# Down products of a two-layer decoder: 25 instead of 18 units of seven products, with tables for the work beside them

### What does this kernel compute?

```python
def swiglu(h, w_gate, w_up, w_down):
    return (jax.nn.silu(h @ w_gate) * (h @ w_up)) @ w_down

for i in range(DEPTH):
    ...
    x = x + mixed
    h = rmsnorm(x, ffn_norm[i])
    x = x + swiglu(h, ffn_w_gate[i], ffn_w_up[i], ffn_w_down[i])
```

### What was edited?

The two passes of the down product have 7 and 5 sevens in layer 0 and 7 and 6 in layer 1, in place of 5 and 4 in both. Each of the 7 new ones takes the place of an eight. Three tables per layer (STAGE_AT, FORM_AT, SUM_AT) say at which half each pair is staged, and each combination and sum is made; before, these followed from the distance to the seven, and high and low part of a staged pair were made at the same half. Staging and forming wait for the place that they overwrite by its exact count (`freed`), not for the half just done. The combinations of the second pass lie in another buffer (`words`, unused then), so that those of the first pass wait only for the accumulator set and those of the second for the last turned hidden words.

```diff
@@ -46,9 +46,26 @@
 STAGE_K = 8
 
 DOWN_PAIRS = 22
-DOWN_SEVENS = ((7, 11, 14, 18, 21), (9, 12, 15, 18))
-DOWN = tuple(tuple("seven" if q in at else "last" if (p, q) == (1, DOWN_PAIRS - 1) else "eight"
-                   for q in range(DOWN_PAIRS)) for p, at in enumerate(DOWN_SEVENS))
+DOWN_SEVENS = (((5, 8, 11, 14, 16, 18, 21), (9, 11, 13, 15, 18)), ((5, 8, 11, 14, 16, 18, 21), (5, 8, 11, 13, 15, 18)))
+STAGE_AT = (((0, 0, 0, 2, 5, 7, 12, 12, 16, 17, 21, 23, 24, 30, 32, 35, 37, 41, 42, 48, 50, 54, 58, 58, 58, 62, 65,
...
+FORM_AT = (((8, 8, 8, 8, 9), (11, 12, 15, 15, 15), (16, 17, 21, 21, 22), (24, 24, 25, 25, 26), (26, 29, 29, 30, 31),
...
+SUM_AT = (((8, 8, 8), (14, 15, 15), (20, 22, 23), (29, 32, 32), (36, 37, 38), (42, 43, 44), (49, 49, 51), (70, 72,
...
+DOWN = tuple(tuple(tuple("seven" if q in at else "last" if (p, q) == (1, DOWN_PAIRS - 1) else "eight"
+                         for q in range(DOWN_PAIRS)) for p, at in enumerate(passes)) for passes in DOWN_SEVENS)
 HIDDEN_MERGE, HIDDEN_WORDS, HIDDEN_LAST = 4, 8, 12
 STAGED = 4
 SECOND_MIX = (0, 1, 2, 4, 5, 6, 7, 9, 11)
@@ -312,7 +330,8 @@
         added_lo = (low_a, low_b)
         xs_sum = [of.rearrange("p (t s) -> p t s", t=2) for of in (sums[:, 0, :], sums[:, 1, :], shared[:, 0, :], hid[:, 0, :])]
         forms = [of.rearrange("p (c q) -> p c q", q=P) for of in (sums[:, 2, :], sums[:, 3, :], shared[:, 1, :], hid[:, 1, :])]
-        down_forms = silu_g[:, 0, :].rearrange("p (c q) -> p c q", q=P)
+        down_forms = [of.rearrange("p (c q) -> p c q", q=P) for of in
+                      (silu_g[:, 0, :], words[:, 0, :, :].rearrange("p m n -> p (m n)").bitcast(F32))]
         oT_hi = sb("oT_hi", [P, KT, SEQ], F32R)
         oT_lo = sb("oT_lo", [P, KT, SEQ], F32R)
         q_nat = sb("q_nat", [P, MT, NB], F32)
@@ -817,15 +829,44 @@
                 def staged_first(p):
                     words_of(p)
                     if p in (18, 19):
-                        (stage_high, stage_low)[p - 18](0)
-
-                starts = [sum(len(PARTS[v]) for v in DOWN[0][:q]) for q in range(DOWN_PAIRS)]
-
-                def down(p, events):
-
-
-                    of, sevens, x0 = DOWN[p], DOWN_SEVENS[p], n.x.c
-                    begin = [sum(len(PARTS[v]) for v in of[:q]) for q in range(DOWN_PAIRS)]
+                        (e.stage_high, e.stage_low)[p - 18](2 * DOWN_PAIRS * layer, n.half.c - 1, layer)
+
+                starts = [[p * sum(len(PARTS[v]) for v in DOWN[layer][0]) + sum(len(PARTS[v]) for v in DOWN[layer][p][:q])
+                           for q in range(DOWN_PAIRS)] for p in range(2)]
+                units = [(p, q) for p in range(2) for q in DOWN_SEVENS[layer][p]]
+                stage_at, form_at, sum_at = STAGE_AT[layer], FORM_AT[layer], SUM_AT[layer]
+
+                def freed(k, base):
+
+
+                    return base - (10, 6, 4, 0)[k] if k < STAGED else base + sum(starts, [])[k - STAGED + 1]
+
+                def jobs(h, base, raw):
+
+
+                    for u, (p, q) in enumerate(units):
+                        for step in range(3):
+                            if form_at[u][step] == h:
+                                e.down_forms(step, p, q, layer)
+                            if sum_at[u][step] == h:
+                                before = starts[units[u - 1][0]][units[u - 1][1]] + len(PARTS["seven"]) if u else 0
+                                make_sums(step, h + AHEAD - before, raw + 2 * (DOWN_PAIRS * p + q) - n.raw.c)
+                        if form_at[u][3] == h:
+                            e.form_high(p)
+                        if form_at[u][4] == h:
+                            e.form_low(p)
+                            n.form.c += 1
+                    for k in range(1, 2 * DOWN_PAIRS):
+                        if stage_at[0][k - 1] == h:
+                            e.stage_high(2 * DOWN_PAIRS * layer + k, freed(k, base), layer)
+                        if stage_at[1][k - 1] == h:
+                            e.stage_low(2 * DOWN_PAIRS * layer + k, None, layer)
+
+                def down(p, events, base, raw):
+
+
+                    of, sevens = DOWN[layer][p], DOWN_SEVENS[layer][p]
+                    begin = [at - starts[p][0] for at in starts[p]]
                     kinds = [kind for v in of for kind in PARTS[v]] + AHEAD * ["pair" if p == 0 else "plain"]
                     for q, what in enumerate(of):
                         for i in range(len(PARTS[what])):
@@ -848,32 +889,17 @@
                             if what == "last" and i == 0:
                                 down_residual(2)
                             events(q, h, h - begin[sevens[-1]] - len(PARTS["seven"]))
-                            following = n.kt.c - DOWN_PAIRS * (2 * layer + p)
-                            stages = what != "seven" and following <= q + 1 + i and p * DOWN_PAIRS + following < 2 * DOWN_PAIRS
-                            if stages:
-                                stage_high(following % DOWN_PAIRS)
-                            for v in sevens:
-                                to = h - begin[v]
-                                if to in (-6, -5, -4):
-                                    e.down_forms(to + 6, v)
-                                if to in (-5, -4, -3):
-                                    since = begin[v] - 2 - max([begin[u] + len(PARTS["seven"]) for u in sevens if u < v], default=0)
-                                    make_sums(to + 5, since, -to - 3)
-                                if to == -3:
-                                    e.form_high()
-                                if to == -2:
-                                    e.form_low()
-                                    n.form.c += 1
-                            if stages:
-                                stage_low(following % DOWN_PAIRS)
+                            jobs(starts[p][0] + h, base, raw)
                         n.taken.c += 1
+                        if what == "seven":
+                            n.unit.c += 1
 
                 def first_pass(q, h, after):
                     if h < 8:
                         mix(h)
                     if h in (2, 4):
                         e.silu(h // 2 - 1)
-                    part = h - starts[q]
+                    part = h - starts[0][q]
                     if part < 2 and q in (HIDDEN_MERGE, HIDDEN_LAST):
                         take_hidden(FB - 2 + (HIDDEN_MERGE, HIDDEN_LAST).index(q), part)
                     if part < 2 and q == HIDDEN_WORDS:
@@ -902,8 +928,9 @@
                 body(FB - 3, LAST_MERGES)
                 joint(range(FIRST_SPOT, len(SPOTS)), staged_first, more=False)
                 n.ups_ahead = False
-                down(0, first_pass)
-                down(1, second_pass)
+                base, raw = n.half.c, n.raw.c - (AHEAD - 1)
+                down(0, first_pass, base, raw)
+                down(1, second_pass, base, raw)
                 if layer == 1:
                     down_residual(3)
 
@@ -1589,17 +1616,17 @@
                     act.wait_ge(half_used, n.half.value(-1))
                     act.activation(shared[:, 0, :], one_g, ACT.Copy).then_inc(one_out, 1)
 
-            def form_high():
+            def form_high(p):
                 n = e.n
                 act.wait_ge(down_formed, n.form.value(1, unit=3))
-                act.activation(form_hi[:, n.form.slot(len(SEVENS)), :, :], down_forms, ACT.Copy).then_inc(down_fhi, 1)
-
-            def stage_high(q):
-
-                n = e.n
-                s = 2 * (n.kt.c % STAGED)
-                act.wait_ge(hT_ready, n.hT.value(unit=2))
-                act.wait_ge(half_used, n.half.value(-1))
+                act.activation(form_hi[:, n.form.slot(len(SEVENS)), :, :], down_forms[p], ACT.Copy).then_inc(down_fhi, 1)
+
+            def stage_high(k, used, layer):
+
+                q = k % DOWN_PAIRS
+                s = 2 * (k % STAGED)
+                act.wait_ge(hT_ready, 2 * (FB * layer + q // 2 + 1))
+                act.wait_ge(half_used, used)
                 act.activation(stage_hi[:, s:s + 2, :], hT[:, 2 * q:2 * q + 2, :], ACT.Copy).then_inc(shi_ready, 1)
 
             e = Steps(begin=begin, first_tiles=first_tiles, second_high=lambda: xT_high(0, 1, None, None),
@@ -1985,39 +2012,40 @@
                                                     op0=ALU.mult, op1=ALU.mult)
                 last.then_inc(acc_free[acc_set], 1)
 
-            def stage_low(q):
-                s = 2 * (e.n.kt.c % STAGED)
-                dve.wait_ge(shi_ready, e.n.kt.value(1))
+            def stage_low(k, used, layer):
+                q = k % DOWN_PAIRS
+                s = 2 * (k % STAGED)
+                dve.wait_ge(shi_ready, k + 1)
                 dve.tensor_tensor(stage_lo[:, s:s + 2, :], hT[:, 2 * q:2 * q + 2, :],
                                   stage_hi[:, s:s + 2, :].bitcast(F32), ALU.subtract).then_inc(slo_ready, 1)
 
-            def make_forms(step, q):
-
-
-                n = e.n
```

(58 more changed lines are left out.)

### What did one profiled run look like?

The page is one execution under the profiler, slowest core; times in us unless marked ns, Lnnn a source line. Parts: engine busy times, 40 slices in busy tenths (PEclk is TensorE's granted clock), DMA queues, the critical chain, the costliest instruction groups (busy, mean ns, idle before and its releaser), DMA issues.

```text
span 2082.6 us, 28699 instructions
## 1 busy us (share of the span) xinstructions
PE 2076.8 (100%) x9673; PEld 1715.1 (82%) x9673; DVE 1728.3 (83%) x2297; ACT 1452.7 (70%) x1972; POOL 100.0 (5%) x79
## 2 busy tenths in 40 slices
PE   9999999999999999999999999999999999999999
PEld 8888888888888888888888888888888888888887
DVE  5776658899999998889767677777999999988888
ACT  6677657677877776656657677666787787777654
POOL 1111000000000000000011101000000000000000
PEclk9999999999999999999999999999999999999999
DMA  8776557787888786665667768676788788876654
GB/s 285 218 224 191 177 167 216 219 260 243 234 256 252 234 230 212 208 210 182 207 212 231 239 210 247 221 225 219 234 242 253 242 234 249 257 224 194 210 195 142
DMA packets 340216, 463.67 MB, mean 223 GB/s; under 512 B 134576, under 2 KB 137360, under 8 KB 340112
## 3 DMA queue, kind: packets, MB, share of 16 engines
q1 hardware_dynamic: 333936, 441.31, 66.2%
q0 software_dynamic: 6080, 20.99, 6.2%
q10 hardware_dynamic: 96, 0.03, 0.0%
HBM read 408.27 MB, written 2.10 MB: 197 GB/s over the span
## 4 chain that ended last, share of the span: by engine, by line
PE 98%; DMA 1%; ACT 1%; DVE 1%; issue 0%; SPq 0%; ACTq 0%; POOLq 0%
PE work L2051 16%; PE work L2053 16%; PE work L2052 16%; PE acc L2051 16%; PE acc L2052 15%; PE acc L2053 15%; PE work L2232 1%; PE work L2270 1%; DMA low_b<-raw 1%; PE work L2182 0%; PE work L2243 0%; ACT w_hi L1320 0%; PE work L2277 0%; DVE w_lo L1622 0%; DMA ident<-in_consts_dram 0%; PE work L2246 0%
## 5 line engine op out<-in xcount | busy, mean ns | idle before, releaser
L1622 DVE TENSOR_TENSOR w_lo<-raw,w_hi 128x1024 fp32r<-128x1024 f32 x716 | 812.0, 1148 | 84.3 <-ACT w_hi L1320 79.1
L1320 ACT ACTIVATE w_hi<-raw 128x1024 fp32r<-128x1024 f32 x716 | 697.5, 995 | 255.5 <-PE work L2053 158.5
L2051 PE MATMUL work<-w_hi,xT_hi 128*128 128x512 f32 x1236 | 481.2, 389 | 0.0
L2053 PE MATMUL work<-w_hi,xT_lo 128*128 128x512 f32 x1236 | 480.9, 389 | 0.0
L2052 PE MATMUL work<-w_lo,xT_hi 128*128 128x512 f32 x1236 | 480.8, 389 | 0.0
L2051 PE MATMUL acc<-w_hi,xT_hi 128*128 128x512 f32 (+1 forms) x898 | 349.7, 389 | 0.6 <-DVE w_lo L1622 0.5
L2053 PE MATMUL acc<-w_hi,xT_lo 128*128 128x512 f32 (+1 forms) x898 | 346.3, 386 | 0.0
L2052 PE MATMUL acc<-w_lo,xT_hi 128*128 128x512 f32 (+1 forms) x898 | 346.2, 386 | 0.0
L1320 ACT ACTIVATE w_hi<-sums 128x1024 fp32r<-128x1024 f32 x196 | 205.7, 1058 | 185.0 <-PE work L2053 138.9
L2053 PEld LDWEIGHTS work<-w_hi,xT_lo 128*128 128x128 f32 x1236 | 232.0, 188 | 48.2
L2052 PEld LDWEIGHTS work<-w_lo,xT_hi 128*128 128x128 f32 x1236 | 232.1, 188 | 48.2
(11 more groups left out here) (203 smaller groups left out, 2399.2 us busy)
## 6 DMA issues: line engine op xcount, KB each, us to landing
raw<-in_ffn_w_down_dram SPq DMA_DIRECT2D x176, 512.0 KB, 4.8
raw<-in_ffn_w_gate_dram SPq DMA_DIRECT2D x160, 512.0 KB, 4.4
raw<-in_ffn_w_up_dram SPq DMA_DIRECT2D x160, 512.0 KB, 5.2
raw<-in_odd_w_in_dram SPq DMA_DIRECT2D x48, 1024.0 KB, 5.8
raw<-in_even_w_in_dram SPq DMA_DIRECT2D x32, 1024.0 KB, 5.8
raw<-in_even_w_out_dram SPq DMA_DIRECT2D x16, 1024.0 KB, 5.1
raw<-in_odd_w_out_dram SPq DMA_DIRECT2D x16, 1024.0 KB, 6.9
low_a<-raw POOLq DMA_DIRECT2D x20, 512.0 KB, 5.8
```

Of the source, the lines that this page charges most:

```text
L1320: act.activation(w_hi[:, s, 0:out], src, ACT.Copy).then_inc(hi_ready, 1)
L1622: dve.tensor_tensor(w_lo[:, s, 0:out], src, w_hi[:, s, 0:out].bitcast(F32), ALU.subtract).then_inc(lo_ready, 1)
L2051: pe.matmul(out_ps, x_hi, wh, start=start, stop=False)
L2053: return pe.matmul(out_ps, x_lo, wh, start=False, stop=stop)
```

### What were the times without the change?

| | before |
|---|---|
| median of three runs | 2085.0 us (2084.95 to 2085.22) |
| profiled execution, its own time | 2084.39 us |
| its span | 2082.6 us |
| PE busy | 2076.8 us, 9673 matmuls |
| PE weight loads busy | 1715.1 us |
| VectorE (DVE) busy | 1728.3 us, 2297 instructions |
| ScalarE (ACT) busy | 1452.7 us, 1972 instructions |
| granted TensorE clock | 1.00 |
| HBM read over the span | 408.27 MB, 197 GB/s |
| chain of waits that ended last | PE 98% |

### Faster or slower?

The kernel needs nearly the same time, 0.24% less.

The changed kernel took 2079.78 us (median of 11 runs, 2079.27 to 2080.89) against 2085.0 us (2083.95 to 2085.62): 5.2 us less, ratio 0.9976 with a 95% interval of 0.9967 to 0.9985.

What follows compares the result with a forecast made beforehand. TensorE was taken to bound the kernel: 21 fewer matmuls at 0.226 us save 4.7 us, 2085.0 - 4.7 = 2080.3 us, with a few tenths of waits likely. Forecast 2080.5 us, 8 times in 10 between 2079.8 and 2084.5.

Steps and rivals of the forecast that it cites:

- 4.7 us were forecast: Down product, TensorE: seven more sevens drop 21 matmuls at 0.226 us each, 4.7 us, all on TensorE's path.
- a few tenths would be lost to waits: Where seven and eight alternate in the first passes: a few short waits of TensorE, a few tenths in all, likely.
- The fear for the first passes: Pairs 14, 16, 18: VectorE needs 12.6 us by durations against TensorE's 10.2, and the ring holds only four halves.
- 6.3 us for each unit: VectorE's added work per seven: splits +1.9 us, sums +2.6 and combinations +1.8; 19 in layer 0, 25 in layer 1.
- 209 of 214 us busy in layer 1: VectorE's busy time, raised from about 184 of 217 us; said to fit only if spread well.
- the idle time before the low parts of the staged pairs: VectorE's 24.1 us waiting for high parts made in the same half; table and freer waits let work run early.
- The way to the slower side: VectorE falls behind through the first passes, TensorE waits some 10 us: 2090 us; slower by over 0.2% had chance 0.12.
- the plain sum of 2080.3: Whole kernel: 2085.0 less 4.7 us for the dropped matmuls, if nothing else moves.

### Why was the prediction right, and where it was not?

The main cause of the outcome is that seven more units of seven products need 21 matmuls fewer, on TensorE, which has no idle time in the down product. Leaving 21 matmuls out of the kernel before, with nothing else changed, gave 2079.41 against 2084.65 us; the whole change gave 2079.78 against 2085.0. Both are 5.2 us.

- That TensorE sets the end and each matmul counts at its distance of 0.227 us, not at its length of 0.389, was right: 4.7 us were forecast, and the traces show 4.5 from the first staged pair to the end (2.1 in layer 0, 2.4 in layer 1). The medians say 5.2; the interval of 3.1 to 6.9 us holds all of these. The 0.5 us between the count (4.8) and the medians is not explained. It also shows in the kernel that only lacks the 21 matmuls, so VectorE's added work is not needed for it. In that kernel's trace layer 1's down product gains 2.7 us, which is the count, and the rest lies ahead of it, where a weight load's wait of 0.7 us for a DMA is missing in that execution. Whether that holds for the medians is open.
- That a few tenths would be lost to waits was right: one new wait of a weight load of 0.4 us in layer 1's down product, by which TensorE lost some 0.25 us. The fear for the first passes, where units of seven and of eight products alternate and VectorE needs 12.6 us by durations against TensorE's 10.2, did not come true: the new wait lies in the second pass, and in layer 0's down product the weight loads wait 0.4 us for VectorE before and after.
- That VectorE's work fits was right, but its size was off, and this is the step that missed. The forecast was 6.3 us for each unit and 209 of 214 us busy in layer 1. Measured: 36.5 us for seven units, 5.2 each, and 192.9 us busy of 200 in layer 1's down product: 96%, where the forecast has 98. The forecast added full durations to a busy time in which neighbours overlap: a 128x1024 subtraction of 1.22 us is followed by the next start after 1.14 us. At 0.08 us for each of a unit's ten more instructions this makes, as an estimate, 0.8 of the 1.1 us between forecast and measurement; the rest was not taken apart.
- That the idle time before the low parts of the staged pairs (24.1 us in layer 1) would be given back by the table that sets high and low part apart was right: 1.2 us are left. The table is needed: with the halves of the staged pairs alone put back to the old rule (high and low part together) the kernel took 2089.56 us, 4.9 over before. It isn't the only part that is needed: with the sums and combinations alone put back to theirs (one each at 6 to 2 halves ahead of the unit) it took 2086.88, and with all of them put back 2092.24. The prediction gave them little weight.
- The way to the slower side was that VectorE can't overlap its instructions further and falls behind, and TensorE waits some 10 us, to 2090 us. The variants with 25 units and other halves for VectorE's and ScalarE's work land there: 2086.9 to 2094.4 us with the same matmuls and the same work. The cause is not the one named, for VectorE still had 9.5 to 13.0 us idle of 200. At the one place that was followed, an instruction that waited for ScalarE held back the low part of the weights that TensorE needed next, and TensorE stood still. With the low part of each pair made in the same half as its high part, all else as in the change, the kernel took 2094.42 us. The change escapes it by its tables; the exact waits and the second buffer alone bring nothing (with them the 18 old units took 2084.68 against 2084.65 us), and whether the tables need them was not run.

The time forecast was 2080.5 us and the measured 2079.78, at the very edge of the range of 2079.8 to 2084.5. Half a microsecond of margin below the plain sum of 2080.3 was narrow for a median whose single runs spread over 1.6 us; that the time fell on the edge and not outside is luck.

### What carries over to other kernels?

A saving on an engine that never waits is worth its count times the distance between starts, as long as the engine that pays for it keeps up; ask then where that engine's idle time lies, since at 96% busy it decides whether a gain of 5 us stays or becomes a loss of 5 to 10. On engines that work in order, an instruction that waits for another engine also holds back those behind it: give it a place a few steps after its input is asked for. Moving such instructions back to that step cost 14.8 us here. When such a table is tested, take it apart part by part, for the parts do not add.

### What did the runs show of the hardware?

A VectorE instruction costs less in a queue than its duration. In the kernel with 25 units and the low part of each pair made in the same half as its high part (2094.42 us), the 128x1024 subtraction that starts at 1899.92 lasts 1.22 us, and the next one starts 1.14 us after it, at 1901.06; after the 128x512 one of 0.69 us at 1899.31 the next started 0.61 us later. The Trainium skill, "VectorE: DVE Perf Modes", section on the TRN2 errata, states (N+151)/0.96 ns for an fp32 tensor_tensor add, 691 ns at 512 elements; the durations of the subtractions agree (679 to 694 ns). The pace of the queue is some 80 ns less.

The busy share hides waits of TensorE. In the variant with only the staged pairs by the old rule (2089.56 us) the page of the profile says PE 100% busy, while the run took 10.1 us more than the changed one. One stall of the 2094.42 us kernel tells how far each row is off: two matmul starts lie 2.06 us apart (1899.13 and 1901.19) instead of 0.227, so 1.83 us are lost, and 0.11 more at the next start; PE's row says 1.67, since a matmul's length of 0.39 us covers the first 0.16, and the weight load's row says 2.10. Over the whole run with the old staged pairs the rows of PE sum to 3.9 us of waits for w_lo and those of PEld to 17.0, with the 10.1 between them. Less the 6.2 us that the same rows of PEld show in the changed kernel it is 10.8, close to the 10.1. The changed kernel's own late matmul at 1991.51 us (some 0.25 us lost) has 0.40 in PEld's row and none in PE's. To find small stalls, the rows of PEld are the ones to read, and as a difference to a run without the stalls. They start early because the load runs ahead: the load for the matmul at 1899.13 began at 1898.91, while the matmul before it ran. The Trainium skill says so too, "TensorE: Matmul & The Clock Gate", section "Step-by-step: what each phase is for"; the trace agrees.

Idle time alone doesn't set the price. The kernel with each low part in the half of its high part had less idle time before the low parts (17.2 us) than the one with only the staged pairs by the old rule (23.7 us) and cost 4.7 us more. What counts, it seems, is whether a low part of the weights (w_lo) with a near deadline stands behind the instruction that waits. That was seen at one place: VectorE stood 1.93 us before the low part of a pair, and TensorE stood still for the w_lo behind it. It was not counted for the other waits.
